# Another order on VectorE and ScalarE in the first units of each span of an up-projection, and the gate's sum ahead of f

## The chip, the cores and the metric

The kernel runs on one core of a Trainium2 chip. The metric is the time of the whole program on the device in microseconds (us), the median of several runs. A core has TensorE (PE, matrix products), VectorE (DVE), ScalarE (ACT), GpSimd (POOL) and SyncE (SP, which here only issues transfers). The engines run on their own and wait for one another through counting semaphores.

## The reference, cut to what matters

A decoder layer with 2048 tokens of width 1024: a mixer, then a gated MLP with a causal depthwise convolution. The change lies in the MLP's first half:

```
h = rmsnorm(x, norm_ffn_pre)
up = causal_depthwise_conv(h @ w_up, conv_w, conv_b)   # three taps along the tokens
gate, val = up[..., :2816], up[..., 2816:]
f = silu(gate) * val
x = x + rmsnorm(f @ w_down, norm_ffn_post)
```

## The kernel before, in words

The program is a row of stages. Up (`phase_up`, L1872 to L2467) computes `up` and `f`; Down multiplies f with `w_down`. Everything is float32 to full precision: each operand is split into a high half (a copy by ScalarE, which rounds it) and a low half (VectorE: whole minus high), and each product is three matmuls (high x high, high x low, low x high).

Up takes the tokens in two spans of 1024 ("parts") and the 2816 gate columns in 22 blocks of 128, each with its block of value columns. One span and one block is a unit: units 0 to 21 are the first span, 22 to 43 the second. A unit is a product of 2 x 2 blocks by a Strassen-like scheme with seven products instead of eight. PE's order in a unit (`UP_ORDER`) is s1t1, a12b21, s2t2, s4b22, s3t3, the a11b11 of the next unit, a22t4; each is 12 matmuls. Results gather in pairs of PSUM banks.

The left operands are weights: a11, a12, a22 and the sums s1, s2, s4, s3, which GpSimd makes (`left_sums`, L2105 to L2113, for unit u+1 in its unit u), ScalarE rounds (`left_half`, L2140) and VectorE takes the low half of (`left_low`, L2243). The right operands are the span's x: seven of them, made anew at the start of a span (`right_half` L2144, `right_low` L2247, operands 0 to 6). SP loads the weights two units ahead (`load_w`, L2004), once the a22 split of the unit that used the buffer is done.

What VectorE does with the products of a unit: `keep_v` (L2278, after s1t1), the gate's even half is copied by ScalarE (L2187), `gate_part` (L2283, the gate's sum, after s2t2; PE waits for it before s3t3, because both use one bank), `gate_odd` (L2299, after s4b22), `value_odd` (L2294, after s3t3; PE waits for it before a22t4), and `value_even` (L2261, after a22t4, in the next unit). ScalarE's `keep_q` (L2150) keeps the next unit's a11b11; PE waits for it before that unit's a12b21. Then comes the convolution: ScalarE computes one tap (L2153), VectorE adds two (`shifted`, L2256), for the gate in the same unit and for the value in the next. ScalarE applies silu (L2220). The product f of the unit before (`f_of`, L2269) is formed in the unit; SP stores it, and in every second unit GpSimd makes four sums of two f blocks (`f_sums`, L1389 to L1394), which SP stores too.

The order on each engine is written out by hand. `units_of` writes the first `written` units and the last two of each span out one by one and puts the rest into a hardware loop of two units. VectorE's `unit` has five forms: the first unit of all, the first of the second span (`start_of_span`), the unit behind that, the last of the first span (`end_of_span`), and the steady form. In the steady form the order is: value_even, a22 split, two value taps, v, f, a11 and s1 splits, gate_part, a12 and s2 splits, gate_odd, s4 split, value_odd, two gate taps, s3 split.

Beside this, GpSimd starts Up with `last_x_sums` (L2085): four sums that are stored (SP, L2014) for the second span; before, it waits for the fifth split of x (`x_done` 5, counted from 2). At the end, unit 43 also splits the first operands of Down: SP waits for the last store of an even f (that of unit 42), loads f back (L2071), ScalarE rounds it (L2197) and VectorE splits it (L2392) ahead of gate_odd and value_odd.

Of the kernel before, what the change touches and what calls it, by code (L numbers as in the profile page):

```python
# [1869 lines left out]


def phase_up(nc, a, c, s, bridge, up_start, down):  # L1872

# [6 lines left out]
    with ExitStack() as stack:  # L1880
# [69 lines left out]
        def tiled(bank):  # L1950
            return bank[:, :].rearrange("p (k n) -> p k n", n=P)


        def units_of(eng, unit):

            for part in range(parts):

                written = 4 if part > 0 else 2
                for j in range(written):
                    unit(part * n_ff + j, part, j, j % 2, part * (n_ff // 2) + j // 2)  # L1960
                with eng.Fori(written // 2, n_ff // 2 - 1) as i:
                    for e in range(2):
                        unit(i * 2 + (part * n_ff + e), part, i * 2 + e, e, i + part * (n_ff // 2))
                for j in range(n_ff - 2, n_ff):
                    unit(part * n_ff + j, part, j, j % 2, part * (n_ff // 2) + j // 2)
# [11 lines left out]
        def turned(part, j):  # L1977

            return part > 0 and isinstance(j, int) and j < 2

        def at_part_end(u, part):
# [12 lines left out]
        with nc.Block() as block:  # L1994
# [83 lines left out]
            def _(pool):  # L2078
# [15 lines left out]

                pool.wait_ge(x_done, 5)
                last_x_sums()
# [33 lines left out]
            def _(act):  # L2130
# [29 lines left out]
                def unit(u, part, j, e, pair):  # L2160
                    last, first = is_last(u), is_first(u)
                    start = first or past_part_end(u, part)
                    ends = at_part_end(u, part)
                    goes_on = not (ends or last)
                    if first:
                        right_half(part, 5)
# [28 lines left out]
                    if last:  # L2195
# [3 lines left out]
                        act.wait_ge(product_done, multiplied(u, "a12b21"))  # L2199
                        act.activation(down["hi"][:, a["d"]:], down["b_f"], ACT.Copy).then_inc(start_hi_done, 1)  # L2200
                    act.wait_ge(gate_even_done, u + 1)
                    act.wait_ge(gate_odd_done, u + 1)
# [10 lines left out]
                    if ends:  # L2213
                        right_half(part + 1, 3)
                    if not last:
                        keep_q(u + 1, 1 - e)
# [16 lines left out]
            def _(dve):  # L2233
# [58 lines left out]
                def value_odd(u, e):  # L2292
                    dve.wait_ge(product_done, multiplied(u, "s3t3"))
                    dve.tensor_tensor(tiles_of(1, 1), tiled(value_chain[e]), tiled(v), ALU.add).then_inc(value_odd_done, 1)  # L2294

# [5 lines left out]
                def end_of_span(u, part, j, e, pair):  # L2301
# [10 lines left out]
                    right_low(part + 1, 1)  # L2312
                    gate_odd(u, e)
                    right_low(part + 1, 2)
                    value_odd(u, e)
                    dve.wait_ge(carried, 1)
# [20 lines left out]
                def unit(u, part, j, e, pair):  # L2337
# [26 lines left out]
                    elif starts:  # L2364
                        start_of_span(u, part, j, e, pair)
                    elif past_part_end(u - 1, part):

                        keep_v(u, e)
# [8 lines left out]
                    else:  # L2377
                        shifted(1, 1 - e, value_tap_done, u - 1, value_conv)
                        carried_columns(u, part, j)
                        keep_v(u, e)  # L2380
                        f_in_front(u, part, j, e, pair)
                        if not last:
                            copy_taps(next_block(u, part, j), 1 - e)
                            left_low(u + 1, part, 1 - e, "a11")
                            left_low(u + 1, part, 1 - e, "s1")
                        gate_part(u, e)
                    if not last:
# [8 lines left out]
                    if last:  # L2396
                        dve.wait_ge(start_hi_done, 2)
                        dve.tensor_tensor(down["lo"][:, a["d"]:], down["b_f"], as_f32(down["hi"][:, a["d"]:]), ALU.subtract)
                    if not (first or starts or past_part_end(u - 1, part)):
                        value_odd(u, e)  # L2400
# [181 lines left out]
```

## Time and profile before

| | us |
|---|---|
| median of 3 runs | 2415.26 |
| lowest, highest | 2412.59, 2415.64 |
| the profiled execution | 2410.85 |
| its span on the core | 2409.2 |
| stage Up in it | about 1106 to 1974 |

The profile is of one execution; times in rows are microseconds from the start of its span. An engine's idle time is listed with what ended it. A row of the timeline has start, duration, engine, line, operation, output<-inputs, shapes, how many are merged, and in brackets the idle time before it and what released it. The duration of a VectorE or GpSimd instruction includes what it waited for memory after it was issued, and an instruction can be issued some 0.08 us before the one ahead of it has ended.

### The profile page before, as it was taken

How to read it: one execution, taken by the hardware profiler on the slowest of the kernel's cores; microseconds unless marked ns; L12 is line 12 of the kernel's file. 1: busy time of each engine (PE TensorE's matmuls, PEld its weight loads, DVE VectorE, ACT ScalarE, POOL GpSimd, SP SyncE). 2: the span in 40 equal slices, each digit the busy share in tenths (PEclk: the TensorE clock that was granted, in tenths of full speed). 3: DMA queues.
4: the chain of work that ended last, by engine and by line, in shares of the span. 5: the costliest groups of instructions: out<-in, count | busy, mean ns of one | idle time of the engine just before them, and what ended most of it. 6: DMA issues, size and time to landing. Idle time of an engine off the chain costs nothing. (4 is left out here: it accounts for less than half of the span.)

```text
span 2409.2 us, 36601 instructions
## 1 busy us (share of the span) xinstructions
PE 2322.4 (96%) x11673; PEld 1945.0 (81%) x11673; DVE 1786.9 (74%) x2104; ACT 1212.7 (50%) x2107; POOL 1015.4 (42%) x769
## 2 busy tenths in 40 slices
PE   8999999999999999997999999999999999999997
PEld 6887887888888888885788888778888878888886
DVE  5434224999999977888898999999999973344685
ACT  4311114889898975556444444544444443342352
POOL 0000002876667754555455554355454520041642
PEclk9999999999999999998999999999999999999999
DMA  6412448343333325677333332533233325455594
GB/s 194 138 50 79 136 126 210 77 108 89 83 90 87 90 82 174 207 225 244 101 117 101 96 109 87 188 96 110 88 115 106 104 92 170 162 175 198 194 311 148
DMA packets 260542, 322.65 MB, mean 134 GB/s; under 512 B 12932, under 2 KB 181820, under 8 KB 255420
## 3 DMA queue, kind: packets, MB, share of 16 engines
q1 hardware_dynamic: 258108, 312.62, 42.0%
q0 software_dynamic: 2304, 8.39, 0.9%
q8 instruction: 70, 1.15, 0.2%
q14 instruction: 60, 0.49, 0.1%
HBM read 211.38 MB, written 109.58 MB: 133 GB/s over the span
## 5 line engine op out<-in xcount | busy, mean ns | idle before, releaser
L833 POOL TENSOR_TENSOR weight<-beta,stick 128x512 f32<-128x512 f32 (+3 forms) x320 | 303.4, 957 | 527.0 <-ACT beta L770 423.5
L2256 DVE SCALAR_TENSOR_TENSOR x<-up_cols,taps,x 128x1024 f32<-128x1024 f32 x174 | 262.4, 1508 | 15.5 <-ACT x L2153 12.3
L876 DVE TENSOR_TENSOR_SCAN stick<-z_ps,stick,beta 128x512 f32<-128x512 f32 x192 | 245.2, 1277 | 14.2 <-ACT z_ps L771 13.0
L535 PE MATMUL out_ps<-hT,w_hi 128*128 128x512 f32 x768 | 239.8, 393 | 2.4 <-DVEq L462 2.4
L2243 DVE TENSOR_TENSOR wu_lo<-wu_sums,wu_hi 128x512 fp32r<-128x512 f32 x171 | 207.7, 1215 | 0.0
L770 ACT ACTIVATE beta<-z_ps 128x512 f32<-128x512 f32 (+3 forms) x320 | 171.3, 535 | 46.9 <-PE z_ps L908 40.7
L2425 PE MATMUL value_chain_ps<-wide,wu_hi 128*128 128x512 f32 x528 | 178.9, 393 | 10.3 <-DVE up_cols L2283 8.3
L2140 ACT ACTIVATE wu_hi<-wu_sums 128x512 fp32r<-128x512 f32 x171 | 107.2, 627 | 154.9 <-PE gate_odd_ps L2425 74.8
L535 PEld LDWEIGHTS out_ps<-hT,w_hi 128*128 128x128 f32 x768 | 144.8, 189 | 34.7 <-DVEq L462 2.8
L925 PE MATMUL wT_ps<-ident,weight 128*128 128x128 f32 x1088 | 171.5, 273 | 1.3 <-POOL weight L833 1.3
L771 ACT ACTIVATE z_ps<-z_ps 128x512 f32<-128x512 f32 (+3 forms) x320 | 172.6, 539 | 0.0
L925 PEld LDWEIGHTS wT_ps<-ident,weight 128*128 128x128 f32 x1088 | 134.3, 140 | 29.7 <-POOL weight L833 2.5
L2153 ACT ACTIVATE x<-up_cols,taps 128x1024 f32<-128x1024 f32 x87 | 108.3, 1245 | 90.5 <-DVE up_cols L2299 71.7
L535 PE MATMUL out_ps<-hT,w_lo 128*128 128x512 f32 x384 | 150.1, 391 | 0.0
L1750 DVE TENSOR_TENSOR down_lo<-down_lo,down_hi 128x1024 fp32r<-128x1024 f32 (+1 forms) x57 | 71.0, 1250 | 93.0 <-ACT down_hi L1668 92.8
L1839 PE MATMUL down_ps<-down_hi 128*128 128x512 f32 x352 | 137.2, 390 | 1.6 <-DVE down_lo L1756 1.6
L2425 PE MATMUL value_chain_ps<-wide,wu_lo 128*128 128x512 f32 x352 | 138.5, 393 | 0.0
L1839 PE MATMUL down_ps<-down_lo,down_hi 128*128 128x512 f32 x352 | 137.1, 389 | 0.0
L1839 PE MATMUL down_ps<-down_hi,down_lo 128*128 128x512 f32 x352 | 137.0, 389 | 0.0
L936 PE MATMUL o_ps<-wT_f,v_f 128*128 128x128 f32 x1024 | 135.3, 275 | 0.0
L2425 PEld LDWEIGHTS value_chain_ps<-wide,wu_hi 128*128 128x128 f32 x528 | 100.0, 189 | 32.2 <-DVE wu_lo L2243 9.1
L936 PEld LDWEIGHTS o_ps<-wT_f,v_f 128*128 128x128 f32 x1024 | 124.4, 192 | 0.0
(279 smaller groups left out, 6198.7 us busy)
## 6 DMA issues: line engine op xcount, KB each, us to landing
f_scratch<-f_sum SPq DMA_DIRECT2D x88, 256.0 KB, 2.0
down_lo<-f_scratch SPq DMA_DIRECT2D x44, 512.0 KB, 3.4
wu_f<-in_w_up SPq DMA_DIRECT2D x42, 512.0 KB, 5.0
bridge<-in_w_up SPq DMA_DIRECT2D x42, 512.0 KB, 5.1
f_scratch<-x SPq DMA_DIRECT2D x66, 256.0 KB, 2.1
down_b<-in_w_down SPq DMA_DIRECT2D x65, 256.0 KB, 3.9
x_scratch<-x SPq DMA_DIRECT2D x56, 256.0 KB, 2.7
first_head<-qk_scratch SPq DMA_DIRECT2D x24, 512.0 KB, 9.7
```

The source lines that it names most:

```text
L535: m = pe.matmul(out_ps[half + j][:, :], w[slot][:, k, :], hT[h][:, k, j * BANK:(j + 1) * BANK], start=(k == 0 and t == 0), stop=(k == kc - ...
L770: act.activation(beta[u % stick_in][:, 0:w], z_ps[u % bank_ring][:, 0:w], ACT.Sigmoid, scale=scale).then_inc(beta_done, 1)
L771: act.activation(z_ps[u % bank_ring][:, 0:w], z_ps[u % bank_ring][:, 0:w], ACT.Sigmoid, scale=-scale).then_inc(rest_done, 1)
L833: pool.tensor_tensor(weight[v % weight_ring][:, 0:w], beta[v % stick_in][:, 0:w], stick[q % 2][:, at:at + w], ALU.mult).then_inc(weight_do ...
L876: dve.tensor_tensor_scan(stick[q % 2][:, at:at + w][:, ::-1], backwards, beta[u % stick_in][:, 0:w], start, ALU.mult, ALU.bypass).then_inc ...
L925: m = pe.transpose(wT_ps[u % bank_ring][:, b * P:(b + 1) * P], weight[u % weight_ring][:, b * P:(b + 1) * P], c["ident"][:, :])
L936: m = pe.matmul(o_ps[q % 2][:, 0, :], v_f[:, key // P + b, :, :], wT_f[whole_before[u] % wT_ring][:, b, :], start=False, stop=False, skip_ ...
L1839: m = pe.matmul(ps[t][:, :], x[left][:, at:at + P], w, start=(not adds and k == 0 and j == 0), stop=(k == n_k - 1 and j == 2), skip_group_ ...
L2153: act.activation(conv[h], cols[:, h, 2:], ACT.Identity, scale=column(3, h, e), bias=column(0, h, e)).then_inc(sem, 1)
L2243: dve.tensor_tensor(a_lo[i], left_source(operand, part, e), as_f32(a_hi[i]), ALU.subtract).then_inc(wu_done, 1)
L2256: dve.scalar_tensor_tensor(out=conv[h], in0=cols[:, h, 2 - back:2 - back + span], scalar=column(kind, h, e), in1=conv[h], op0=ALU.mult, op ...
L2425: m = pe.matmul(bank[:, :], w[left][:, k, :], x[right][:, k, :], start=(not adds and k == 0 and t == 0), stop=(k == half - 1 and t == 2), ...
```

## The change

The number of written-out units becomes 4 in the first span and 6 in the second (`CATCH_UP`, before 2 and 4). Units 1 to 3 of the first span and 1 to 5 of the second (`behind`) take VectorE's order that only the second unit of the second span had: v, gate_part, a11 split, two value taps, value_odd, s1 split, f. In them, and in the very first unit, ScalarE's keep_q stands ahead of the gate's tap. In the steady form f and the copy of the next taps move behind the a11 and s1 splits and gate_part, in the last unit too. In the last unit of the first span value_odd moves ahead of the split of operand 2. value_odd also waits for the value taps of the unit before. GpSimd's `last_x_sums` waits for the sixth split of x instead of the fifth.

```diff
+CATCH_UP = (4, 6)
...
-                written = 4 if part > 0 else 2
+                written = CATCH_UP[part]
...
+        def behind(part, j):
+            return isinstance(j, int) and 1 <= j < CATCH_UP[part]
...
-                pool.wait_ge(x_done, 5)
+                pool.wait_ge(x_done, 6)
                 last_x_sums()
...
+                    q_first = first or behind(part, j)
...
+                    if q_first:
+                        keep_q(u + 1, 1 - e)
                     act.wait_ge(gate_even_done, u + 1)
                     act.wait_ge(gate_odd_done, u + 1)
                     act.wait_ge(taps_done, u + 1)
...
-                    if not last:
+                    if not (last or q_first):
                         keep_q(u + 1, 1 - e)
...
                 def value_odd(u, e):
                     dve.wait_ge(product_done, multiplied(u, "s3t3"))
+                    if not is_first(u):
+                        dve.wait_ge(value_conv, 2 * u)
...
                     right_low(part + 1, 1)
                     gate_odd(u, e)
+                    value_odd(u, e)
                     right_low(part + 1, 2)
-                    value_odd(u, e)
...
-                    elif past_part_end(u - 1, part):
-
+                    elif behind(part, j):
                         keep_v(u, e)
                         gate_part(u, e)
                         left_low(u + 1, part, 1 - e, "a11")
...
                         carried_columns(u, part, j)
                         keep_v(u, e)
+                        if not last:
+                            left_low(u + 1, part, 1 - e, "a11")
+                            left_low(u + 1, part, 1 - e, "s1")
+                        gate_part(u, e)
                         f_in_front(u, part, j, e, pair)
                         if not last:
                             copy_taps(next_block(u, part, j), 1 - e)
-                            left_low(u + 1, part, 1 - e, "a11")
-                            left_low(u + 1, part, 1 - e, "s1")
-                        gate_part(u, e)
...
-                    if not (first or starts or past_part_end(u - 1, part)):
+                    if not (first or starts or behind(part, j)):
                         value_odd(u, e)
```

## Rows read from the trace of the kernel before

**Rows 1.** The page, part 1: busy time, share of the span and instructions.

```profile
PE 2322.4 (96%) x11673; PEld 1945.0 (81%) x11673; DVE 1786.9 (74%) x2104; ACT 1212.7 (50%) x2107; POOL 1015.4 (42%) x769
```

**Rows 2.** Waits of PE, whole span: waiter <- releaser, total us, times, longest.

```profile
PE value_chain_ps L2425 <- DVE up_cols L2283: 8.3, 2, 4.6
PE value_chain_ps L2425 <- DVE up_cols L2294: 5.6, 3, 2.7
...
PE gate_even_ps L2425 <- ACT up_q L2150: 2.9, 3, 1.7
```

**Rows 3.** Timeline of PE in Up: products that began after a wait.

```profile
1131.15 0.70 PE L2425 MATMUL value_chain_ps<-x_t,wu_hi 128*128 128x512 f32 x2 [0.97 <-DVE up_cols L2294]
1138.54 0.70 PE L2425 MATMUL gate_even_ps<-wide,wu_hi 128*128 128x512 f32 x2 [1.71 <-ACT up_q L2150]
1150.76 0.76 PE L2425 MATMUL value_chain_ps<-wide,wu_hi 128*128 128x512 f32 x1 [3.77 <-DVE up_cols L2283]
...
1540.76 0.70 PE L2425 MATMUL value_chain_ps<-x_t,wu_hi 128*128 128x512 f32 x2 [1.98 <-DVE up_cols L2294]
...
1598.98 0.77 PE L2425 MATMUL value_chain_ps<-wide,wu_hi 128*128 128x512 f32 x1 [4.57 <-DVE up_cols L2283]
...
1968.99 0.71 PE L2425 MATMUL value_chain_ps<-x_t,wu_hi 128*128 128x512 f32 x2 [2.67 <-DVE up_cols L2294]
```

**Rows 4.** Stretches: units 1, 10, 21, 23, 24; PE, PEld, DVE, ACT, POOL, PEclk, DMA.

```profile
1133.95:1160.54 26.59, 21.11 (x85) 16.73 (x84) 23.68 (x25) 12.87 (x17) 12.72 (x9) 0.94 0.17 49
1312.86:1331.90 19.04, 19.04 (x85) 15.77 (x84) 18.26 (x19) 8.28 (x12) 12.39 (x8) 1.00 0.42 138
1522.30:1543.57 21.27, 19.29 (x85) 15.69 (x84) 20.30 (x17) 13.27 (x10) 7.71 (x4) 1.00 0.82 294
1562.61:1582.44 19.83, 19.32 (x86) 15.69 (x84) 19.26 (x20) 8.15 (x12) 14.08 (x8) 1.00 0.39 126
1582.44:1609.84 27.40, 22.19 (x86) 17.54 (x84) 25.14 (x25) 11.27 (x16) 15.61 (x10) 0.88 0.29 94
```

**Rows 5.** Timeline of DVE and POOL, units 0 and 1.

```profile
1120.38 3.24 DVE L2247 TENSOR_TENSOR x_t_lo<-x_t_lo,wide 128x2048 fp32r<-128x2048 f32 x1
...
1130.92 1.15 DVE L2243 TENSOR_TENSOR wu_lo<-wu_sums,wu_hi 128x512 fp32r<-128x512 f32 x1
...
1143.53 0.68 DVE L2243 TENSOR_TENSOR wu_lo<-bridge,wu_hi 128x512 fp32r<-128x512 f32 x1
...
1149.93 0.68 DVE L2283 TENSOR_TENSOR up_cols<-value_chain_ps,up_v 128x512 f32<-128x512 f32 x1
...
1118.55 7.93 POOL L2085 TENSOR_TENSOR x<-x 128x512 f32<-128x512 f32 x4 [19.59 <-DVE wide L2247]
1126.44 1.81 POOL L2105 TENSOR_TENSOR wu_sums<-bridge 128x512 f32<-128x512 f32 x1
```

**Rows 6.** Timeline of DVE, units 21 and 24.

```profile
1537.74 2.27 DVE L2247 TENSOR_TENSOR wide<-wide 128x2048 fp32r<-128x2048 f32 x1
...
1590.21 0.87 DVE L2243 TENSOR_TENSOR wu_lo<-bridge,wu_hi 128x512 fp32r<-128x512 f32 x1 [0.44 <-ACT wu_hi L2140]
...
1598.15 0.68 DVE L2283 TENSOR_TENSOR up_cols<-value_chain_ps,up_v 128x512 f32<-128x512 f32 x1
```

**Rows 7.** Timeline of POOL and DVE, unit 9, an odd unit of the steady order.

```profile
1303.23 2.26 POOL L2105 TENSOR_TENSOR wu_sums<-bridge 128x512 f32<-128x512 f32 x1 [6.86 <-DMA bridge<-in_w_up]
...
1307.49 1.30 POOL L2111 TENSOR_TENSOR wu_sums<-bridge,wu_sums 128x512 f32<-128x512 f32 x1
...
1307.62 0.69 DVE L2294 TENSOR_TENSOR up_cols<-value_chain_ps,up_v 128x512 f32<-128x512 f32 x1 [1.36 <-PE value_chain_ps L2425]
```

**Rows 8.** Timeline of DVE and ACT, unit 43, the last.

```profile
1958.09 1.22 DVE L2269 TENSOR_TENSOR x<-x 128x1024 f32<-128x1024 f32 x1
1960.92 0.69 DVE L2283 TENSOR_TENSOR up_cols<-value_chain_ps,up_v 128x512 f32<-128x512 f32 x1 [1.61 <-PE value_chain_ps L2425]
...
1964.72 1.06 ACT L2197 ACTIVATE wu_hi<-wu_lo 128x1024 fp32r<-128x1024 f32 x1 [5.93 <-DMA wu_lo<-f_scratch]
```

## The prediction

> **What bounds the kernel now.** The profile's page comes first: TensorE is busy for 96% of the span [rows 1], so only time in which it stands idle, or runs at half clock, can be won. The list of its waits then tells whom it waits for in this stage: VectorE's gate sum (L2283), VectorE's odd value sum (L2294) and ScalarE's q (L2150) [rows 2]. The timeline says where [rows 3]: every large wait lies in units 0 and 1, in unit 21 (the first span's last), in units 23 and 24, or in unit 43, the last. The stretches confirm it [rows 4]: a unit of the loop takes 19.04 us with PE busy throughout, seven products of 2.72 us each, while unit 1 takes 26.59, unit 21 takes 21.27, unit 23 19.83 and unit 24 27.40. Over 19.04 these are 7.55, 2.23, 0.79 and 8.36 us. The clock is in them: it is 0.94 in unit 1 and 0.88 in unit 24, so at levels of 1.0 and 0.5 about 3.2 and 6.6 us ran at 1.2 GHz, which cost 1.6 and 3.3 us behind stalls of 3.77 and 4.57 us; behind 1.98 us in unit 21 it stayed at 1.00.
>
> **First span, units 0 and 1.** VectorE and GpSimd hinder each other whenever both read SBUF: the sixth split of x (x_t_lo) took 3.24 us beside GpSimd's four x sums, and 2.27 is what such a split takes alone [rows 5, 6]. With the sums waiting for the sixth split they start at about 1122.7, not 1118.55. So s3t3, which waits for that split, starts 0.96 earlier; GpSimd then loses to VectorE instead. Laid out again, with one going ahead of the other in turn (two splits of weights and the seventh of x against three sums), the odd value sum comes at 1128.3 and the a22t4 of unit 0 starts near 1129.1 rather than 1131.15, but the fourth sum ends near 1130.9 and the first weight sum of unit 1, now at 1126.44, only follows there [rows 5]. Behind it stand in one chain 1.3 us of GpSimd [rows 7], a rounding by ScalarE, a wait for GpSimd's second sum and the split itself, 3.2 in all: the s1 split ends near 1134.1 where it ended at 1132.07. PE reaches s1t1 at 1131.8 and waits until 1134.2, against 1133.95 before [rows 4]. This part loses 0.25 us, and VectorE comes out of unit 0 about 2.1 us later. SP's queue has the same four stores ahead of the load of unit 2's weights, which so starts some 4 us later; its first sum starts near 1137, and the 2.1 us include that.
>
> ScalarE's q moves ahead of the gate tap and the s3 half. It waits for the next unit's a11b11, which is done at 1128.7, and nothing behind it on ScalarE could go before the gate's odd sum; so the q stall of 1.71 us at 1138.54 [rows 3] goes.
>
> In unit 1 the gate sum comes 6.40 us behind the a22 split (1143.53 to 1149.93) [rows 5]: two shifted taps, v, f and two weight splits lie between. In the new order only v does, and 1.2 us remain: 5.2 earlier, 2.1 later through the sums, 3.1 in all. s3t3 would start at 1147.65; PE is there at 1145.1 (1134.2 and four products), so a stall of 2.5 us stays out of 3.77. What of the clock? 2.5 is nearer to the last unit's 2.67 than to 1.98, and PE's idle near 1133 comes before it, so I keep unit 1's loss of 1.6. First span: 3.1 us gained; the ends are 1.4 (a further drop behind the idle near 1133) and 4.7 (none).
>
> **End of the first span, unit 21.** The odd value sum moves ahead of one split of x, 2.27 us [rows 6]. It takes that split's place at 1537.74 and ends at 1538.42, 16.1 us into the unit, and a22t4 is due at 16.3 (six products of 2.72). The stall of 1.98 and its tail go: 2.23 gained. What is late next is that split, and PE needs it 5 us later. The added wait for the value taps costs nothing: VectorE did those taps earlier in the same unit.
>
> **Second span.** PE arrives in unit 22 2.2 us earlier, VectorE does not. Its order there is unchanged: the last x split ends near 1557.3, then comes the odd value sum, and a22t4 waits 0.4. The q for unit 23 is still kept behind unit 22's gate tap, which waits for VectorE: the two q waits of this span have 1.2 us together (2.9 less 1.71) [rows 2, 3], and the first of them, part of unit 23's 0.79, grows by 1.1, so unit 23 is about 0.8 longer than it was. From unit 23 on q is early, and the second wait goes. In unit 24 the gate sum stands 7.94 us behind the a22 split (1590.21 to 1598.15) [rows 6]; in the new order 1.2. It is done near 1591.2, where PE reaches s3t3 near 1592.3. All of 8.36 goes, stall and clock. Units 25 to 27 in this order leave 0.3 to 1 us to spare. VectorE now stands still for s2t2 in front of the taps; the f product, late with them, releases GpSimd's sums and SP's stores later, and both queues reach their next work in time. Second span with unit 21: 2.23 - 0.4 - 0.8 + 8.36 = 9.4 us gained; the ends are 6 (a stall of 1 us left in unit 24 with half its clock loss) and 10.6 (no new wait in units 22 and 23).
>
> **The steady order.** The f product moves behind the gate sum, and that sum must wait for s2t2. In even units VectorE is there some 1.7 us early, so f ends 3.6 us later than before, and GpSimd's four f sums with it; GpSimd's next four weight sums run into the odd unit and against its taps. I laid a pair of units out: each VectorE split behind a GpSimd sum 1.1 longer, as the 1303.23 row shows for the other side (2.26 for the 1.30 of one alone) [rows 7]. The odd unit's gate sum then ends 0.67 us before s3t3, and its odd value sum, now at 1307.62, 2.5 us ahead of a22t4 at 1310.14 (1312.86 - 2.72) [rows 4, 7], ends 0.48 ahead. So I price it at nothing: PE covers it, and that cover is thin.
>
> **The last unit.** Here the same exchange is not free. f of unit 42 ran at 1958.09, ahead of the gate sum, which PE released at 1960.92 [rows 8]. SP stores it, and only then loads the next stage's first operand back; ScalarE waited for that until 1964.72, and VectorE's queue puts the odd gate and value sums behind its split. PE's 2.67 us at 1968.99 are this chain [rows 3]. Now f starts at 1961.53 (1960.92 + 0.61): everything behind it comes 3.44 us later, and the stall is 6.1 us. From the longer half-clock stretch behind 4.57 than behind 3.77 [rows 4] I add 1.0: 4.4 lost, ends 3.4 and 5.1.
>
> The Trainium skill, page "TensorE: Matmul & The Clock Gate", section "Part 1: The HAM clock gate (the "warmup" mystery)", has the gate's ratio follow how busy the engine was just before. By that rule the lengthened stall would be paid for twice, by 4.4 us; without it, by 3.4.
>
> **Sum.** 3.1 + 9.4 + 0 - 4.4 = 8.1 us. The rows are of an execution of 2410.85 us (span 2409.2), 4.4 below the median of the runs shown; from it the sum gives 2402.75, from the median 2415.26 it gives 2407.1. Written-out units execute what the loop executed; more code to fetch is bounded by the one issue wait of PE in all the stage, under 2 us, and I take nothing.
>
> **Rivals.**
> - *The odd units slip.* Place: value_odd in 16 odd units of the steady order. Each further GpSimd sum that gets in front costs VectorE 1.16 us, of which 0.48 are covered. One more: 0.68 x 16 = 10.9, 2.8 us slower than before (2418). Two: 1.84 x 16 = 29.4, 21 slower (2436.6). It decides from 8.1/16 = 0.5 us an odd unit. For it: VectorE is busy for 18.26 of 19.04 us of an even unit [rows 4]. Against: while VectorE waits for s2t2, GpSimd has the memory for itself. 0.10.
> - *The late x sums eat the first span.* If the first weight sum costs 3 us more than I found, unit 1 keeps its stall: 9.4 - 4.4 = 5, time 2410.3; with a second clock drop 2412. For it: these sums are on the path already (s1 split, 1130.92 [rows 5]). 0.14.
> - *The last unit is unhurt*, because the store lands earlier than the row suggests: 12.5 gained, 2402.8. Against: the wait row names the transfer. 0.08.
> - *Unit 24 stays*: something other than VectorE's order holds its gate sum (a half by ScalarE). Then nothing is left: 2415. Against: the a22 split and v ran 4 us before. 0.06.
> - My forecast: 0.62.
>
> **Numbers.** About 0.2%, 4.8 us, is what a measurement of this kernel can tell from no change. Faster: 0.57 of the forecast's 0.62, 0.04 of the late sums, 0.08 of the unhurt end: 0.69. Same: 0.05 + 0.10 + 0.02 + 0.04 = 0.21. Slower: 0.08 from the slipped units, 0.02 from unit 24 kept with the end's loss: 0.10. The range joins the ends of the terms: at best 4.7 + 10.6 - 3.4 = 11.9 and 2 us of scatter, 2401.5; at worst 1.4 + 6 - 5.1 = 2.3, 2413, and to 2415.5 for part of the rivals.
>
> **What would show it.** Right: no wait of PE above 0.7 us in units 21 and 24, one of about 2.2 at unit 1's s1t1 and of 2.5 at its s3t3, one of up to 1.6 in unit 23, about 6.1 in unit 43, and 19.04 us in every unit of the loop. Wrong: odd units longer than 19.04, a half-clock stretch in unit 24, or a last unit as before.

## The result and the profile after

The changed kernel takes 2418.93 us (median of 14 runs, 2415.35 to 2422.19), the kernel before 2413.51 beside it (14 runs, 2409.52 to 2416.97). The ratio is 1.0021, 95% interval 1.0014 to 1.0028: slower by 5.4 us, where 8.1 us less were predicted. The profiled execution took 2419.3 us, with a span of 2417.6.

The page, part 1, of the kernel after; beside [rows 1] TensorE's busy time rises by 6 us for the same 11673 products, and its mean granted clock over the span falls from 0.990 to 0.986:

```profile
PE 2328.4 (96%) x11673; PEld 1947.5 (81%) x11673; DVE 1796.5 (74%) x2104; ACT 1202.3 (50%) x2107; POOL 1022.5 (42%) x769
```

The waits of PE after (waiter, releaser, total us, times, longest), answering to [rows 2]. The gate sum is now L2295, the odd value sum L2308, keep_q L2159:

```profile
PE value_chain_ps L2439 <- DVE up_cols L2295: 9.4, 3, 3.4
PE value_chain_ps L2439 <- DVE up_cols L2308: 7.1, 3, 6.1
PE value_odd_ps L2439 <- DVE wu_lo L2255: 2.0, 1, 2.0
PE gate_even_ps L2439 <- ACT up_q L2159: 1.4, 1, 1.4
```

The gate sum held PE up for 8.3 us in two places; now it does for 9.4 in three. The timeline of PE says where, answering to [rows 3]:

```profile
1136.16 0.50 PE L2439 MATMUL value_odd_ps<-wide,wu_hi 128*128 128x512 f32 x1 [2.01 <-DVE wu_lo L2255]
1150.37 0.77 PE L2439 MATMUL value_chain_ps<-wide,wu_hi 128*128 128x512 f32 x1 [3.04 <-DVE up_cols L2295]
1213.66 0.47 PE L2439 MATMUL value_chain_ps<-wide,wu_hi 128*128 128x512 f32 x1 [3.00 <-DVE up_cols L2295]
1564.51 0.70 PE L2439 MATMUL value_chain_ps<-x_t,wu_hi 128*128 128x512 f32 x2 [0.38 <-DVE up_cols L2308]
1571.56 0.70 PE L2439 MATMUL gate_even_ps<-wide,wu_hi 128*128 128x512 f32 x2 [1.35 <-ACT up_q L2159]
1678.63 0.66 PE L2439 MATMUL value_chain_ps<-wide,wu_hi 128*128 128x512 f32 x1 [3.40 <-DVE up_cols L2295]
1975.86 1.19 PE L2439 MATMUL value_chain_ps<-x_t,wu_hi 128*128 128x512 f32 x2 [6.09 <-DVE up_cols L2308]
```

Unit 24 is gone from the list. The rows at 1213.66 and 1678.63 are new: they lie in units 4 and 28, where nobody waited before, and these are the first units behind the written-out ones. The stretches of units 1, 4, 21, 23, 24, 28 and 31, with the columns of [rows 4]:

```profile
1136.16:1161.52 25.36, 22.32 (x84) 17.87 (x85) 22.62 (x23) 10.91 (x17) 11.93 (x8) 0.87 0.29 84
1199.62:1223.56 23.94, 20.94 (x86) 16.84 (x84) 22.72 (x25) 10.22 (x15) 13.56 (x8) 0.93 0.32 104
1528.20:1547.66 19.46, 19.46 (x86) 15.61 (x85) 18.42 (x16) 12.31 (x11) 7.71 (x4) 1.00 0.93 339
1567.32:1588.00 20.68, 19.33 (x86) 15.69 (x85) 20.10 (x20) 8.75 (x13) 14.91 (x9) 1.00 0.43 141
1588.00:1607.04 19.04, 19.04 (x86) 15.77 (x85) 17.82 (x21) 8.16 (x12) 6.63 (x5) 1.00 0.26 78
1664.18:1688.48 24.30, 20.90 (x85) 16.82 (x84) 23.25 (x25) 10.22 (x15) 13.53 (x8) 0.93 0.32 104
1726.88:1746.02 19.14, 19.14 (x86) 15.69 (x85) 18.67 (x19) 8.36 (x12) 10.21 (x7) 1.00 0.25 75
```

Units 4 and 28 take 4.9 and 5.3 us over 19.04: a stall of 3.0 and 3.4, and behind each some 3.4 us at 1.2 GHz (0.93 over the unit), which cost most of the other 1.9 us.

**The balance.** Each unit was measured from the first product of its s1t1 to that of the next unit, in every profile of this study. The columns give what the units of a group take over 19.04 us each, unit 43 and Up whole (Up from the first a11b11 to the end of the last a22t4), and ahead of them the time from that a11b11 to unit 0's s1t1, which varies from 4.1 to 5.3 us between executions of the same instructions.

| kernel | to s1t1 | units 0-5 | 6-20 | 21 | 22-29 | 30-42 | unit 43 | Up |
|---|---|---|---|---|---|---|---|---|
| before | 4.31 | 11.72 | 0 | 2.23 | 9.15 | 0 | 21.00 | 867.13 |
| before, again | 5.26 | 12.64 | 0 | 2.24 | 7.99 | 0 | 20.82 | 867.67 |
| after | 4.71 | 15.57 | 0 | 0.42 | 7.86 | 0.65 | 24.36 | 872.29 |
| e1 catch-up shorter | 4.25 | 11.98 | 0 | 0.42 | 7.81 | 0.63 | 24.24 | 868.05 |
| e2 last f first | 5.26 | 12.76 | 0 | 0.42 | 7.90 | 0.53 | 21.25 | 866.83 |
| e3 sums at fifth split | 5.25 | 10.17 | 0 | 0.43 | 7.20 | 0.57 | 24.80 | 867.14 |
| e4 f in front | 4.23 | 15.36 | 0 | 0.05 | 10.46 | 0 | 20.80 | 869.62 |
| e5 f before odd sum | 4.19 | 10.80 | 0 | 0.41 | 10.27 | 0.58 | 25.17 | 870.14 |
| e6 catch-up everywhere | 4.65 | 10.72 | 0.57 | 8.35 | 2.49 | 0.06 | 28.89 | 874.45 |
| e7 f first everywhere | 4.24 | 6.48 | 1.24 | 5.58 | 7.01 | 4.24 | 26.21 | 873.72 |
| e9 none and one | 5.25 | 10.41 | 0 | 0.39 | 7.42 | 0.02 | 21.27 | 863.48 |
| e10 one and one | 4.13 | 9.19 | 0 | 0.40 | 7.38 | 0.06 | 21.05 | 860.93 |
| e11 long, two edits | 5.26 | 10.18 | 0 | 0.41 | 7.23 | 0.53 | 21.23 | 863.56 |
| e12 q early in 22 | 4.93 | 9.17 | 0 | 0.42 | 7.39 | 0.17 | 21.26 | 862.06 |

After against before, by the first two profiles: +0.40 ahead of unit 0, +3.85 in units 0 to 5, -1.81 in unit 21, -1.29 in units 22 to 29, +0.65 behind them, +3.36 in unit 43: 5.16 us, beside 5.4 between the medians. (The two profiled spans differ by 8.4 us. The other 3.2 lie ahead of Up and behind it, where the start of Up alone varies from 1105.6 to 1110.3 us between these profiles.)

**Why units 4 and 28 stall.** Two stretches of VectorE's timeline after: unit 4 (from 1199.62), and units 26 and 27 (from 1626.08 and 1645.13).

```profile
1206.26 0.68 DVE L2273 TENSOR_TENSOR up_cols<-value_chain_ps,up_q 128x512 f32<-128x512 f32 x1
...
1208.51 2.60 DVE L2268 SCALAR_TENSOR_TENSOR x<-up_cols,taps,x 128x1024 f32<-128x1024 f32 x2 [0.18 <-ACT x L2162]
1211.03 0.68 DVE L2290 TENSOR_TENSOR up_v<-value_odd_ps,up_q 128x512 f32<-128x512 f32 x1
1211.63 0.68 DVE L2255 TENSOR_TENSOR wu_lo<-bridge,wu_hi 128x512 fp32r<-128x512 f32 x1
1212.23 0.68 DVE L2255 TENSOR_TENSOR wu_lo<-wu_sums,wu_hi 128x512 fp32r<-128x512 f32 x1
1212.84 0.68 DVE L2295 TENSOR_TENSOR up_cols<-value_chain_ps,up_v 128x512 f32<-128x512 f32 x1
...
1632.80 0.68 DVE L2273 TENSOR_TENSOR up_cols<-value_chain_ps,up_q 128x512 f32<-128x512 f32 x1
...
1639.90 0.69 DVE L2308 TENSOR_TENSOR up_cols<-value_chain_ps,up_v 128x512 f32<-128x512 f32 x1 [0.37 <-PE value_chain_ps L2439]
...
1646.76 4.11 DVE L2268 SCALAR_TENSOR_TENSOR x<-up_cols,taps,x 128x1024 f32<-128x1024 f32 x2 [0.36 <-ACT x L2162]
...
1652.49 0.68 DVE L2273 TENSOR_TENSOR up_cols<-value_chain_ps,up_q 128x512 f32<-128x512 f32 x1
```

L2273 is `value_even`, VectorE's first work in every unit; how far into a unit it starts is called VectorE's *lag* here. In a steady unit of the kernel after it is 0.2 to 1.4 us (0.2 to 1.6 before). In the catch-up order it is 6.7 us in unit 26 (1632.80 - 1626.08) and 7.4 in unit 27 (1652.49 - 1645.13), and it does not shrink: 6.65, 7.35, 6.70, 7.35, 6.59 in units 24 to 28. The order itself holds it there. Its `value_odd` needs s3t3, which PE finishes 13.6 us into a unit without stalls (five products of 2.72), so in even units VectorE waits for it, 0.37 us at 1639.90; and behind `value_odd` stand the s1 split, f, the next taps, four more splits, gate_odd and two gate taps, 12.6 us up to the next `value_even` (1639.90 to 1652.49). 13.8 + 12.6 - 19.04 = 7.4. In odd units VectorE comes to `value_odd` later, 14.7 us into unit 27, with less work behind it, and does not wait; what it makes up there, to 6.6 us, goes in the next even unit's wait. In this order a lag of that size costs PE nothing, since the gate sum stands close behind `value_even`. In the steady order the two value taps, v and two splits stand ahead of it: 6.58 us in unit 4 (1206.26 to 1212.84). The first steady unit gets the whole lag, and pays.

The kernel before had this too. Its unit 23 has the catch-up order, and its unit 24, the first steady one, began `value_even` 6.6 us in (row below, against 1582.44 in [rows 4]). Unit 24's stall of 4.57 us was the lag that unit 23 left, and giving units 24 to 27 unit 23's order moves it to unit 28.

A row of VectorE's timeline in unit 24 of the kernel before:

```profile
1589.08 0.68 DVE L2261 TENSOR_TENSOR up_cols<-value_chain_ps,up_q 128x512 f32<-128x512 f32 x1
```

### The profile page after: what moved, and what is told of

The parts are those of the page before. It is cut to its first block and busy times, and to the rows that moved or that the text cites. A ratio compares the mean times of both kernels' runs of the same rounds, so it can differ in the third digit from the quotient of the medians.

```text
span 2417.6 us, 36423 instructions
## 1 busy us (share of the span) xinstructions
PE 2328.4 (96%) x11673; PEld 1947.5 (81%) x11673; DVE 1796.5 (74%) x2104; ACT 1202.3 (50%) x2107; POOL 1022.5 (42%) x769
## 5 line engine op out<-in xcount | busy, mean ns | idle before, releaser
L2268 DVE SCALAR_TENSOR_TENSOR x<-up_cols,taps,x 128x1024 f32<-128x1024 f32 x174 | 297.1, 1707 | 12.9 <-ACT x L2162 8.3
L876 DVE TENSOR_TENSOR_SCAN stick<-z_ps,stick,beta 128x512 f32<-128x512 f32 x192 | 245.2, 1277 | 14.7 <-ACT z_ps L771 13.4
L2255 DVE TENSOR_TENSOR wu_lo<-wu_sums,wu_hi 128x512 fp32r<-128x512 f32 x171 | 188.4, 1102 | 3.9 <-ACT wu_hi L2149 3.9
L1389 POOL TENSOR_TENSOR f_sum<-x 128x512 f32<-128x512 f32 x22 | 37.2, 1691 | 227.1 <-DVE x L2281 191.9
```

Of the source, the lines that this page charges most:

```text
L876: dve.tensor_tensor_scan(stick[q % 2][:, at:at + w][:, ::-1], backwards, beta[u % stick_in][:, 0:w], start, ALU.mult, ALU.bypass).then_inc ...
L2255: dve.tensor_tensor(a_lo[i], left_source(operand, part, e), as_f32(a_hi[i]), ALU.subtract).then_inc(wu_done, 1)
L2268: dve.scalar_tensor_tensor(out=conv[h], in0=cols[:, h, 2 - back:2 - back + span], scalar=column(kind, h, e), in1=conv[h], op0=ALU.mult, op ...
```

## The experiments

The edits are against the kernel after unless another is named. Theory: the stall sits in whichever unit is the first steady one. Rivals: it belongs to units 4 and 28 by themselves, to f's place, or to the longer program. e1 to e8 ran once each, in us: e1 2418.43, e2 2415.28, e3 2419.69, e4 2417.43, e5 2414.64, e6 2423.11, e7 2419.10, e8 2413.94, with the kernel before at 2413.34 beside e1 to e4 and 2413.89 beside the others. Such single times scatter by 3 us and more to either side (the kernel after ran from 2415.35 to 2422.19); Up and the units are steadier, and the readings rest on them.

### Where the stall sits

**e1**, two catch-up units fewer in each span, written-out units as after:

```diff
-            return isinstance(j, int) and 1 <= j < CATCH_UP[part]
+            return isinstance(j, int) and 1 <= j < CATCH_UP[part] - 2
```

> The changed kernel with the catch-up order in unit 1 of the first span and in units 23 to 25 alone; as many units written out as before this edit (4 and 6), so that the loops still begin with units 4 and 28. Theory (hand-off: the catch-up order ends each unit some 5 to 6 us late on VectorE, and the first unit in the steady order behind it, with two value taps ahead of the gate sum, makes PE pay): the stalls of 3.0 us in unit 4 and 3.4 in unit 28 vanish, and stalls of 1 to 3.5 us before s3t3 stand in unit 2 and unit 26. Rival (the loop's entry costs it, by code or branches): the stalls stay in units 4 and 28, and units 2 and 26 take 19.04.

The stalls moved with the order. Units 4 and 28 take 19.04 us, units 2 and 26 now 23.12 and 24.25. The timeline of PE in e1:

```profile
1172.35 0.47 PE L2439 MATMUL value_chain_ps<-wide,wu_hi 128*128 128x512 f32 x1 [2.18 <-DVE up_cols L2295]
1637.20 0.47 PE L2439 MATMUL value_chain_ps<-wide,wu_hi 128*128 128x512 f32 x1 [3.32 <-DVE up_cols L2295]
```

Units 22 to 29 lose 7.81 us with the stall in 26, and 7.86 with it in 28: two more units in the catch-up order bring nothing.

**e4**, the steady form as before the change (f and the a11 and s1 splits ahead of the gate sum), the written-out units as after:

```diff
                         keep_v(u, e)
+                        f_in_front(u, part, j, e, pair)
                         if not last:
+                            copy_taps(next_block(u, part, j), 1 - e)
                             left_low(u + 1, part, 1 - e, "a11")
                             left_low(u + 1, part, 1 - e, "s1")
                         gate_part(u, e)
-                        f_in_front(u, part, j, e, pair)
-                        if not last:
-                            copy_taps(next_block(u, part, j), 1 - e)
```

> The changed kernel with f and the copy of the next taps ahead of the a11 and s1 splits and the gate sum again in the steady form, the last unit included; the written-out units stay as changed. Theory: unit 43 falls by 3.3 us; the units 31, 33 to 41 that take 19.13 to 19.17 fall to 19.04; in the hand-off units 4 and 28 f stands ahead of the gate sum, so the stalls of 3.0 and 3.4 grow by about 1.2 each, with 1.7 or more of clock. In sum 3 us shorter to 1 us longer than the changed kernel. Rival (the new steady order itself makes the stalls in units 4 and 28): they vanish here.

With f ahead of the sum again, the same lag of 6.64 and 6.59 us cost 2.3 us more. PE in e4, units 4, 28 and 43:

```profile
1213.93 0.76 PE L2438 MATMUL value_chain_ps<-wide,wu_hi 128*128 128x512 f32 x1 [5.28 <-DVE up_cols L2295]
...
1681.24 0.77 PE L2438 MATMUL value_chain_ps<-wide,wu_hi 128*128 128x512 f32 x1 [5.69 <-DVE up_cols L2295]
...
1974.70 0.70 PE L2438 MATMUL value_chain_ps<-x_t,wu_hi 128*128 128x512 f32 x2 [2.70 <-DVE up_cols L2308]
```

So f's exchange does help where VectorE is late. It also shows what the exchange costs in this kernel: without it odd units 31 to 41 take 19.04 us (19.13 to 19.17 after), and unit 43 takes 20.80 (24.36 after). The odd units' loss is not the exchange's alone, though: e9, e10 and e12 below keep it in the steady form and lose 0.02, 0.06 and 0.17 us in units 30 to 42. What the two more written-out units per span or the longer catch-up add to it was not tested.

**e6**, the catch-up order in every unit but the first of all, the two span starts, the last of the first span and the last of all:

```diff
-            return isinstance(j, int) and 1 <= j < CATCH_UP[part]
+            return not (isinstance(j, int) and j == 0) and not (part == parts - 1 and isinstance(j, int) and j == n_ff - 1)
```

> The changed kernel with the catch-up order as it stands in every unit but the first of each span, the last of the first span and the very last one, loops included: there is no hand-off in units 4 and 28. Theory (the hand-off makes the stall): units 4 and 28 take 19.04; VectorE stays some 6 us late, PE waits little as long as that order goes on, and the debt falls due in unit 21 (steady-like order) with a stall of 2 to 4 us ahead of its s3t3, and partly in unit 43. Rival (the order of catch-up units can't be kept up and costs PE in each): many units above 19.04, Up longer than in the changed kernel.

Units 4 and 28 are whole (19.04), and the lag stays at 6.6 and 7.5 us, even and odd, through fifteen units in a row. It falls due in the units that have another order, 21 and 43. VectorE in units 14 and 15 of e6, and PE in units 21 and 43:

```profile
1406.39 0.69 DVE L2308 TENSOR_TENSOR up_cols<-value_chain_ps,up_v 128x512 f32<-128x512 f32 x1 [0.70 <-PE value_chain_ps L2439]
...
1418.99 0.68 DVE L2273 TENSOR_TENSOR up_cols<-value_chain_ps,up_q 128x512 f32<-128x512 f32 x1
...
1543.00 0.76 PE L2439 MATMUL value_chain_ps<-wide,wu_hi 128*128 128x512 f32 x1 [5.92 <-DVE up_cols L2295]
...
1979.28 1.19 PE L2439 MATMUL value_chain_ps<-x_t,wu_hi 128*128 128x512 f32 x2 [7.60 <-DVE up_cols L2308]
```

Unit 21 took 27.39 us, with a stall of 5.92 where I had expected 2 to 4.

**e5**, in the catch-up order the odd value sum goes behind the s1 split, f and the next taps, so that less stands behind it:

```diff
                         carried_columns(u, part, j)
-                        value_odd(u, e)
                         left_low(u + 1, part, 1 - e, "s1")
                         f_in_front(u, part, j, e, pair)
                         copy_taps(next_block(u, part, j), 1 - e)
+                        value_odd(u, e)
```

> The changed kernel with f, the next taps and the s1 split ahead of the odd value sum in the catch-up order (units 1 to 3 and 23 to 27); nothing else. Theory (VectorE stands idle ahead of the odd value sum in that order and hands the lost time on): in units 2 and 24 to 26 that idle time of up to 1.6 us is used, VectorE leaves units 3 and 27 earlier by 1 to 2 us, and the stalls of 3.0 in unit 4 and 3.4 in unit 28 fall to 1 to 2.4 us; above all a clock drop less in one of them. Rival (VectorE's lateness is not made of idle time but of its being hindered by GpSimd's sums, which come earlier here): the two stalls change by less than 0.5 us.

The lag at units 4 and 28 fell to 4.33 and 4.35 us, and their stalls to 0.70 and 1.17. But the late odd value sum held PE up in unit 23 itself, for 3.13 us and half clock behind (24.51 us for the unit). PE in e5, units 23 and 28:

```profile
1580.99 1.19 PE L2439 MATMUL value_chain_ps<-x_t,wu_hi 128*128 128x512 f32 x2 [3.13 <-DVE up_cols L2308]
...
1674.54 0.47 PE L2439 MATMUL value_chain_ps<-wide,wu_hi 128*128 128x512 f32 x1 [1.17 <-DVE up_cols L2295]
```

Units 22 to 29 lost 10.27 us instead of 7.86. Over the kernels with the new steady order (e9 and e10 come below) the lag at the first steady unit predicts its stall:

| first steady unit | lag | stall | difference |
|---|---|---|---|
| unit 1 of e9 | 8.18 | 4.54 | 3.64 |
| unit 4 of after | 6.64 | 3.00 | 3.64 |
| unit 2 of e1 | 5.80 | 2.18 | 3.62 |
| unit 2 of e10 | 5.69 | 2.07 | 3.62 |
| unit 4 of e5 | 4.33 | 0.70 | 3.63 |
| unit 26 of e1 | 6.74 | 3.32 | 3.42 |
| unit 24 of e10 | 6.62 | 3.21 | 3.41 |
| unit 28 of after | 6.59 | 3.40 | 3.19 |
| unit 28 of e5 | 4.35 | 1.17 | 3.18 |

The steady order absorbs 3.6 us of lag in the first span and 3.2 to 3.4 in the second, and PE stands for the rest.

### The two other losses

**e2**, in the last unit f goes ahead of the gate sum, as before the change:

```diff
+                        if last:
+                            f_in_front(u, part, j, e, pair)
                         gate_part(u, e)
-                        f_in_front(u, part, j, e, pair)
                         if not last:
+                            f_in_front(u, part, j, e, pair)
                             copy_taps(next_block(u, part, j), 1 - e)
```

> The changed kernel with f ahead of the gate sum again in unit 43 alone. Theory (the store of f and the load behind it set the end of the stage): PE's wait ahead of unit 43's a22t4 falls from 6.09 to about 2.67 us and unit 43 is 3.3 us shorter; all else as in the changed kernel. Rival (the end is bound by another transfer): the wait stays above 5.

Unit 43 took 21.25 us instead of 24.36, its stall 2.92 instead of 6.09. The chain from f over the store and the load back to ScalarE's rounding is 3.1 of the 3.4 us that the unit lost. In the kernel after it reads, on VectorE and ScalarE (before: [rows 8]):

```profile
1964.37 0.69 DVE L2295 TENSOR_TENSOR up_cols<-value_chain_ps,up_v 128x512 f32<-128x512 f32 x1 [2.46 <-PE value_chain_ps L2439]
1964.98 1.22 DVE L2281 TENSOR_TENSOR x<-x 128x1024 f32<-128x1024 f32 x1
...
1971.60 1.06 ACT L2207 ACTIVATE wu_hi<-wu_lo 128x1024 fp32r<-128x1024 f32 x1 [9.35 <-DMA wu_lo<-f_scratch]
```

**e3**, GpSimd's x sums wait for the fifth split again:

```diff
-                pool.wait_ge(x_done, 6)
+                pool.wait_ge(x_done, 5)
```

> The changed kernel with GpSimd's x sums waiting for the fifth split again. Theory (the later sums give back what they win): the wait of 0.99 ahead of unit 0's s3t3 becomes 1.95, the wait of 2.01 ahead of unit 1's s1t1 goes, and the wait of 3.04 ahead of unit 1's s3t3 falls to 1 or less, since VectorE leaves unit 0 about 2 us earlier; units 0 and 1 are together 1 to 4 us shorter. Rival (the later sums help): units 0 and 1 together are longer by 1 us or more.

The wait at unit 1's s1t1 went, and its s3t3 waits 0.78 us where it waited 3.04. Units 0 and 1 took 43.34 us together; e1 and e4, with the sums at the sixth split and, as here, unit 1 at full clock, took 45.98 and 45.87. So that edit of the change loses 2.5 to 2.6 us. PE in unit 1 of e3:

```profile
1150.41 0.47 PE L2439 MATMUL value_chain_ps<-wide,wu_hi 128*128 128x512 f32 x1 [0.78 <-DVE up_cols L2295]
```

### What varies by itself

**e8** is the kernel before, unchanged, to see what differs between two of its profiles and whether the code ahead of Up does.

> The kernel before, as it is, for a second profile. Theory (nothing ahead of Up is touched): Up starts anywhere from 1106 to 1110 us, as in the profiles of the changed kernels, and its units repeat: 23.2, 26.6 or less by a clock drop, 21.27 in unit 21, 27.4 in unit 24. Rival (the longer program of the changed kernel costs time ahead of Up): Up starts again within 0.5 us of 1106.4, where the changed kernels start at 1108 to 1110.

Up began at 1109.15 us (1106.43 before, 1108.08 after, 1105.61 in e11 with the longer program), so the longer program costs nothing ahead of Up. Unit 1 took 27.44 us against 26.59 with the same stall (3.79 and 3.77 us), and ran a longer stretch at half clock, 6.8 us against 3.4; in unit 24 that stretch was the shorter one (3.4 against 6.8, and 27.00 against 27.40 us for the unit). The stretch of half clock around unit 1's s3t3 in e8:

```profile
1152.77:1159.60 6.83, 5.12 (x12) 4.09 (x13) 5.47 (x7) 1.24 (x1) 3.75 (x3) 0.50 0.11 40
```

### Kernels meant to be faster

**e7** puts together e5, e6, e2 and e3.

> An attempt at a faster version: the catch-up order with f ahead of the odd value sum in every unit but the first of each span and the last of each, f ahead of the gate sum in the last unit, GpSimd's x sums at the fifth split again. Theory: no hand-off stall in units 4 and 28, unit 43 at about 21, units 0 and 1 at about 43.3 together; since VectorE no longer idles ahead of the odd value sum it also gets rid of its lateness within some units, so unit 21 stays below 20.5. Up is 8 to 11 us shorter than in the kernel before. Rival (VectorE stays late, as GpSimd's sums hinder it): a stall above 2 us in unit 21, and Up is 3 to 7 us shorter than before.

It failed: units 0 to 5 lose only 6.48 us, the least of all, but unit 21 takes 24.62, unit 23 24.11, and odd units 31 to 41 take 19.71 to 19.77. VectorE's lag stays near 4.4 us in even and 6.5 in odd units. Unit 21, with its own order, pays 3.97 us ahead of s3t3, and the late odd value sum itself holds PE up in unit 23 (2.90 us) and in the odd units from 31 on (0.4 each). Up is 873.72 us.

**e9** has no catch-up unit in the first span and one, unit 23, in the second; the written-out units are 2 and 4 as before; with the edits of e2 and e3. **e10** is the same with unit 1 as a second catch-up unit, and **e11** is the kernel after with the edits of e2 and e3 alone.

```diff
-CATCH_UP = (4, 6)
+CATCH_UP = (2, 4)
...
-            return isinstance(j, int) and 1 <= j < CATCH_UP[part]
+            return isinstance(j, int) and 1 <= j < (1, 2)[part]
```

(in e10 `(2, 2)[part]`)

> The changed kernel with three edits: the catch-up order in no unit of the first span and in unit 23 alone of the second (2 and 4 units written out, as before), f ahead of the gate sum in the last unit, GpSimd's x sums at the fifth split. Theory (VectorE has next to no spare time, so lateness grows with every catch-up unit, by some 0.5 us, and PE pays it at the hand-off; f behind the gate sum saves 1.2 to 2.3 us of it): unit 1 stalls about 1.9 us ahead of s3t3, unit 24 about 2.3, unit 43 as in the kernel before; no other stall above 1 us but unit 0's. Up 4 to 8 us shorter than before (867.4), the whole 0.998 to 0.9965 of before. Rival (long catch-up is needed): stalls of 3.5 us or more in unit 1 or 24, and no gain.

> As the run before, with the catch-up order in unit 1 as well. Theory: unit 1 stalls about 0.8 us as in the run with the sums at the fifth split, and unit 2 pays 1 to 2.2 at the hand-off; in sum within 1.5 us of the run before. Rival (catch-up units do repay lateness): no stall above 0.5 us in unit 2, and 1.5 us or more shorter than the run before.

> The changed kernel with two edits: f ahead of the gate sum in the last unit, and GpSimd's x sums at the fifth split; the catch-up order stays in units 1 to 3 and 23 to 27. Theory: the two single edits add up: Up 869.4 to 872.3 less 3.3 less 2.6 or more, so about 864 to 866; stalls of about 3.0 in unit 4 and 3.4 in unit 28 stay. The whole 0.998 to 1.000 of before. Rival (the two do not add): Up as in either alone, 867.

| kernel | median | runs | ratio to before | 95% |
|---|---|---|---|---|
| before | 2413.59 | 22 | | |
| e9 | 2410.42 | 11 | 0.9984 | 0.9975 to 0.9993 |
| e10 | 2407.76 | 7 | 0.9975 | 0.9964 to 0.9986 |
| e11 | 2410.93 | 10 | 0.9990 | 0.9981 to 1.0000 |

e10 beats both kernels, by 5.8 us the one before (the kernel after did not run beside it). PE in e10, units 1, 2, 24 and 43, and the stretches of units 1, 2 and 24:

```profile
1146.06 0.47 PE L2441 MATMUL value_chain_ps<-wide,wu_hi 128*128 128x512 f32 x1 [0.76 <-DVE up_cols L2295]
...
1167.46 0.54 PE L2441 MATMUL value_chain_ps<-wide,wu_hi 128*128 128x512 f32 x1 [2.07 <-DVE up_cols L2295]
...
1594.11 0.52 PE L2441 MATMUL value_chain_ps<-wide,wu_hi 128*128 128x512 f32 x1 [3.21 <-DVE up_cols L2295]
...
1963.47 1.19 PE L2441 MATMUL value_chain_ps<-x_t,wu_hi 128*128 128x512 f32 x2 [2.93 <-DVE up_cols L2308]
```

```profile
1134.26:1154.35 20.09, 19.33 (x86) 15.69 (x84) 19.42 (x21) 9.84 (x14) 10.03 (x7) 1.00 0.23 65
1154.35:1177.33 22.98, 20.91 (x86) 16.86 (x84) 21.74 (x24) 10.31 (x15) 13.30 (x8) 0.93 0.33 108
1579.86:1603.96 24.10, 20.89 (x85) 16.82 (x84) 23.12 (x25) 10.22 (x15) 12.60 (x8) 0.93 0.32 104
```

It still pays at each span's hand-over. By the table it gains 2.5 us over before in units 0 to 5, 1.8 in unit 21 and 1.8 in units 22 to 29, and has neither the odd units' loss nor unit 43's. Unit 1 pays 0.76 us, but hands unit 2 a lag of 5.69, which costs 2.07 and a clock drop. In e9 unit 1 takes the lag of 8.18 itself and stalls 4.54 us, more than the 1.9 that I had expected.

**e12** is e10 with the q of unit 22 kept early too, for the wait of 1.32 us at unit 23's a12b21:

```diff
-                    q_first = first or behind(part, j)
+                    q_first = first or past_part_end(u, part) or behind(part, j)
```

> The run with the catch-up order in units 1 and 23 alone (e10), with ScalarE's q ahead of the gate tap in unit 22 too. Both theories: the wait of 1.32 us ahead of unit 23's a12b21 goes and unit 23 takes 19.1 to 19.6. Theory (VectorE's lateness is handed on until PE pays it): the stall ahead of unit 24's s3t3 grows by 1.0 to 1.6 from 3.21, units 22 to 24 together stay within 0.5 us of 64.47, and the whole is as in that run (0.997 to 0.998 of before). Rival (each stall is its own cost): unit 24 keeps 24.1, units 22 to 24 take about 63.1, and Up is 1.3 us shorter.

2408.48 us (10 runs; 0.998, 0.9971 to 0.999, against a before of 2413.73): no better than e10. The wait for q went, and one of 1.21 us for the gate sum came in the same unit, at s3t3; units 22 to 24 take 64.49 us together, in e10 64.47. PE only waited three products later for the same late VectorE. My expectation had the sum right and the place wrong: unit 23 still took 20.53 us, and unit 24's stall grew by 0.1 us (3.33) where 1.0 to 1.6 was said.

## Why the prediction was wrong

Its terms, with the group they cover, in us gained:

| term | predicted | measured |
|---|---|---|
| first span, units 0 and 1 | 3.1 | 1.07 (3.8 and 3.9 in e1 and e4, at full clock in unit 1) |
| first span, unit 4 | - | -4.89 |
| unit 21 | 2.23 | 1.81 |
| units 22 and 23 | -1.2 | -1.47 |
| unit 24 | 8.36 | 8.36 |
| units 28 and 29 | - | -5.58 |
| steady order, odd units of 30 to 42 | 0 | -0.65 |
| unit 43 | -4.4 | -3.36 |
| ahead of unit 0's s1t1 | - | -0.40 |
| sum | 8.1 | -5.1 |

- **The step that failed** is "All of 8.36 goes, stall and clock. Units 25 to 27 in this order leave 0.3 to 1 us to spare", and with it the first span's "3.1 us gained". Each unit in the new order was laid out and found to be in time, which it is but for the waits named for units 1 and 23; the unit behind the last of them was not laid out. The spare in that order is only the distance of its own gate sum from s3t3. It says nothing of VectorE's lag, which unit 23 already left at 6.6 us in the trace of before. Units 4 and 28 together cost 10.15 us (4.89 and 5.26); with them alone the forecast's sum turns from 8.1 gained to 2 lost.
- **The clock in unit 1.** A loss of 1.6 us was kept, with ends of 1.4 gained for a further drop and 4.7 for none. Behind a stall of 3.04 us unit 1 took 25.36; behind 3.03 and 3.05 in e1 and e4, with the same orders there, 22.51 at full clock. So 2.85 us of the measured loss are the half clock, and with it the 1.07 gained is below the lower end. Why it came in the one and not in the others is not shown, and the ground for the choice (2.5 us nearer to 2.67 than to 1.98) does not hold: 3.03 to 3.08 did not bring it in three profiles, 2.07 did in e10.
- **An end of the range.** The second span's lower end, a stall of 1 us left with half the clock loss of 3.3, makes 9.4 - 1 - 1.65 = 6.75, not 6; the measured time lies beyond either.
- **Right in place and size:** the wait at unit 1's s1t1 (2.2 said, 2.01 found), at its s3t3 (2.5 and 3.04), unit 22's (0.4 and 0.38), unit 23's (up to 1.6, and 1.35), unit 24 whole, unit 21 but for 0.42. The price of the late x sums was also near: 0.25 and 2.1 said, 2.5 to 2.6 by e3. It was counted, but not that the edit should then be left out.
- **The steady order:** the thin cover held in the first span (units 6 to 20: 0), and lacked 0.09 to 0.13 us in the odd units of the second, where [rows 7] of the first span had been the model.
- **Unit 43:** the stall was right to 0.01 us, and the extra clock loss of 1.0 did not come. The Trainium skill, page "TensorE: Matmul & The Clock Gate", section "Part 1: The HAM clock gate (the "warmup" mystery)", had been weighed there: by its rule 4.4 us, without it 3.4. The trace has 3.36, and does not show the stall being paid for twice. The half clock did last longer, 6.8 us against 3.4, but it began at 1972.29, and 3.6 us of it lie in the stall itself, where PE stood anyway:

```profile
1972.29:1979.11 6.82, 3.25 (x8) 2.60 (x9) 5.60 (x6) 2.62 (x4) 0.00 (x0) 0.50 0.00 0
```

- **The rival that ended slower** was the odd units' slip, from 0.5 us each; they slipped by 0.1. The end on that side came by a mechanism that was no rival at all: the lag handed to the first steady unit.

What stays open: why the same stall sometimes brings the half clock and sometimes not, and whether an order between the two could give the lag back little by little at no stall; e5 and e7 are two attempts that did not.

## What to carry to other kernels

When a stall behind an engine with little spare time is removed by another order, write down how late that engine leaves the last reordered unit, and lay out the first unit of the old order with that lateness: a stall that only passes on is seen there. An order that lets the matmuls go on can hold the late engine late for good, if it puts an instruction that needs a late product ahead of much of its work. A price list of each edit by itself made the better kernel here: of the 11.4 us of Up that e10 gains over the kernel after, 8.7 come from undoing the two edits that e2 and e3 had priced (e11). The other 2.6 come with fewer catch-up units, and 1.1 of these are the time ahead of unit 0's s1t1, which varies by itself.

## What the runs showed that was not expected

**The half clock comes or stays away behind equal stalls.** Unit 1's stall of 3.0 us brought it in the kernel after and in e6 (25.36 and 25.34 us) and not in e1 and e4 (22.51 each), with the same instructions in that unit, nor behind 3.08 us in e5. Waits of 2.07 to 3.4 us in the first steady units brought it each time (0.93 of the unit).

**Half clock ahead of a stall cost nothing.** In e2 the half clock came earlier in unit 1, behind the 2.02 us wait at its s1t1, and lasted 3.4 us. PE then reached s3t3 later and waited 1.44 us there instead of 3.03; the unit took 22.51 us all the same, since VectorE's gate sum set the start of s3t3. That stretch, and PE at s3t3:

```profile
1139.77:1143.18 3.41, 3.41 (x9) 2.65 (x8) 3.41 (x4) 1.29 (x3) 2.33 (x3) 0.50 0.64 184
```

```profile
1153.24 0.47 PE L2441 MATMUL value_chain_ps<-wide,wu_hi 128*128 128x512 f32 x1 [1.44 <-DVE up_cols L2295]
```

**A near-tie between VectorE and GpSimd decides a wait.** In unit 22 GpSimd's first f sum and VectorE's split of a weight sum come due together. In the kernel after the f sum was ahead, and the split took 1.78 us; in e3 a split got by in 0.68 and the sum took 2.35. The timeline of both engines, first of after, then of e3:

```profile
1566.18 1.75 POOL L1389 TENSOR_TENSOR f_sum<-x 128x512 f32<-128x512 f32 x1 [27.73 <-DVE x L2281]
1566.70 1.78 DVE L2255 TENSOR_TENSOR wu_lo<-wu_sums,wu_hi 128x512 fp32r<-128x512 f32 x1
```

```profile
1563.34 2.35 POOL L1389 TENSOR_TENSOR f_sum<-x 128x512 f32<-128x512 f32 x1 [27.72 <-DVE x L2281]
1563.86 0.68 DVE L2255 TENSOR_TENSOR wu_lo<-wu_sums,wu_hi 128x512 fp32r<-128x512 f32 x1
```

The q stall of unit 23 was 1.35 us in the one and 0.25 in the other, and unit 23 took 20.68 and 19.87. The other profiles bear this out: the wait is 0.24 to 0.25 us where the split got by (e3, e5, e7, e11) and 1.32 to 1.35 where it took 1.78 (after, e1, e2, e4, e6, e9, e10). The kernel before went one way in one profile and the other in the next (1.78 us, and 0.68 in e8), with the same instructions.
